# The state-space stage of a hybrid decoder layer: column and row groups on the matrix engine, decay rows by DMA

### What does this kernel compute?

```python
acum = jnp.cumsum(dt * a, axis=2)
seg = acum[:, :, :, None] - acum[:, :, None, :]
decay = jnp.exp(jnp.where(causal, seg, -jnp.inf))
cb = jnp.einsum('bcign,bcjgn->bcijg', cm, bm)
m = cb[..., None] * decay * dt[:, :, None]
y = jnp.einsum('bcijgk,bcjgkp->bcigkp', m, x)
w_end = jnp.exp(acum[:, :, -1:] - acum) * dt
local = jnp.einsum('bclgn,bclgk,bclgkp->bcgkpn', bm, w_end, x)
chunk_decay = jnp.exp(acum[:, :, -1])
# scan over chunks: s <- chunk_decay * s + local; s_prev is s before the chunk
y = y + jnp.einsum('bclgn,bcgkpn->bclgkp', cm, s_prev) * jnp.exp(acum)[..., None]
```

### What was edited?

Decay sums are transposed once (bank 6), stored as rows in DRAM, and each head's row is read back broadcast to all partitions (`load_decay`). The samples' state term becomes four products of 32 columns each in four column groups; VectorE picks each sample's own block out of them (`picked`, `ysamp`), and a matmul with `unstack` adds it to y. The samples' update is two matmuls on rows 0 to 31 and 32 to 63. VectorE scales and adds each sample's state in one operation. The output matmuls alternate between the two heads. The gate block is computed in two halves, the next pair's transposes come between them, and the gate blocks alternate between banks 4 and 5. The stage's loops are unrolled on all engines, and GpSimd has no part in it. The core of the diff:

```diff
 # SyncE
+            def load_decay(c):
+                for h in range(2):
+                    sp.dma_start(spread[h][:], act_d[2 * c + h:2 * c + h + 1, 0:T].broadcast_to([P, T])).then_inc(
+                        bc_loaded[h], 16)
...
             for c in range(KC):
-                sp.wait_ge(bank_free[2], use("ssd", 2, c + c // 4 + 1))
+                if c + 1 < KC:
+                    sp.wait_ge(S["exp_ready"], c + 1)
+                    load_decay(c + 1)
+                sp.wait_ge(bank_free[2], use("ssd", 2, c))
...
 # GpSimd
-            with gp.Fori(0, G) as g:
-                for k in range(4):
...
-                    gp.tensor_tensor(s0[:, par], s0[:, par], bc(dec, P), ALU.mult).then_inc(S["scaled"], 1)
...
 # ScalarE
+            for c in range(KC):
+                if c:
+                    ac.wait_ge(bank_ready[7], use("ssd", 7, c - 1))
+                for h in range(2):
+                    ac.wait_ge(bc_loaded[h], 16 * (c + 1))
+                    ins = ac.activation(cs[:, h], spread[h][:, P:T], ACT.Exp)
+                ins.then_inc(S["cs_exp"], 1)
+                ac.wait_ge(S["seg_ready"], c + 1)
+                ac.activation(mt[:, :, 0:NP], mt[:, :, 0:NP], ACT.Exp)
+                ac.activation(mt[0:NS, :, NP:T], mt[0:NS, :, NP:T], ACT.Exp).then_inc(S["exp_ready"], 1)
+                ac.wait_ge(bank_ready[2], use("ssd", 2, c))
+                if c:
+                    ac.wait_ge(S["sf_out"], 16 * c)
+                ac.activation(s1T, bank[2][:, 0:P], ACT.Copy)
+                ac.activation(sfin, bank[2][:, P:2 * P], ACT.Copy).then_inc(bank_free[2], 1)
+                if c + 1 < KC:
+                    turned_state(c + 1)
+                b = 4 + c % 2
+                ac.wait_ge(bank_ready[b], use("ssd", b, c // 2))
+                ac.wait_ge(S["y_done"], c + 1)
+                ac.activation(vb[:, c], bank[b][:, 0:T], ACT.Copy).then_inc(bank_free[b], 1)
...
 # TensorE, before the stage
+            fill("acT", 6)
+            pe.wait_ge(bank_free[7], use("cum", 7))
+            for q, (t0, rows) in enumerate(TOK):
+                nc.tensor.transpose(bank[6][0:H, t0:t0 + rows], nacum[0:rows, q], ident[0:rows, 0:rows])
...
 # TensorE, the stage
-                        for h in range(2):
-                            pe.wait_ge(S["ud_ready"], of(g, 16, 4 * k + 2 * h + 2))
-                            pe.wait_ge(bank_free[5 + h], of(g, 4, use("ssd", 5 + h) - 1 + k))
-                            nc.tensor.matmul(bank[5 + h][:, 0:NP], ones[:], ud[h][:, 0:NP], start=True, stop=True)
-                            nc.tensor.matmul(bank[5 + h][:, NP:T], ones[0:NS, :], ud[h][0:NS, NP:T],
-                                             start=True, stop=True).then_inc(bank_ready[5 + h], 1)
...
-                            for b in range(NB):
-                                mm = nc.tensor.matmul(y[:, NP + NL * b:NP + NL * (b + 1)], s0T[:, b, hc],
-                                                      cs[:, h, P + NL * b:P + NL * (b + 1)], start=False,
-                                                      stop=True, skip_group_check=True)
...
+            group_products(0)
+            group_tokens(0)
+            to_tokens(0)
+            for c in range(KC):
+                g, k = c // 4, c % 4
+                pe.wait_ge(S["xw_ready"], c + 1)
+                pe.wait_ge(S["bexp_ready"], g + 1)
+                for r in range(2):
+                    pe.wait_ge(bank_free[r], use("ssd", r, 2 * c + 1) - 1)
+                    nc.tensor.matmul(bank[r][:], xw[NS * r:NS * (r + 1), 3], bexp[NS * r:NS * (r + 1)], start=True,
+                                     stop=True).then_inc(bank_ready[r], 1)
+                pe.wait_ge(bank_free[2], use("ssd", 2, c) - 1)
...
+                gate_columns(c, 0)
+                pe.wait_ge(S["cs_ready"], c + 1)
+                pe.wait_ge(bank_free[2], use("ssd", 2, c))
+                for h in range(2):
+                    for r in range(2):
+                        q = 2 * h + r
+                        mm = nc.tensor.matmul(bank[2][NS * q:NS * (q + 1), 2 * P:2 * P + 4 * HD], cs[:, h, P:P + NS],
+                                              s0T[:, 4 * r:4 * r + 4, HD * h:HD * (h + 1)], start=True, stop=True)
+                mm.then_inc(S["samp_ready"], 1)
+                if c + 1 < KC:
+                    to_tokens(c + 1)
...
+                gate_columns(c, 1).then_inc(bank_ready[4 + c % 2], 1)
+                pe.wait_ge(S["m_ready"], c + 1)
+                pe.wait_ge(S["ysamp_ready"], c + 1)
+                pe.wait_ge(bank_free[7], use("ssd", 7, c) - 1)
+                hcs = [slice(HD * h, HD * (h + 1)) for h in range(2)]
+                for h, hc in enumerate(hcs):
+                    nc.tensor.matmul(bank[7][hc, 0:P], xdt[:, 0, hc], mt[:, h, 0:P], start=True, stop=True)
...
+                for h, hc in enumerate(hcs):
+                    mm = nc.tensor.matmul(bank[7][hc, NP:T], ysamp[hc], unstack[hc], start=False, stop=True)
+                mm.then_inc(bank_ready[7], 1)
...
 # VectorE, for each pair: skip_and_gate(c - 1), then
+                for h in range(2):
+                    ve.wait_ge(bc_loaded[h], 16 * (c + 1))
+                    for q, (t0, rows) in enumerate(TOK):
+                        ins = ve.tensor_scalar(mt[0:rows, h, t0:t0 + rows], spread[h][0:rows, t0:t0 + rows],
+                                               nacum[0:rows, q, 2 * c + h:2 * c + h + 1], 0.0, ALU.add, ALU.min)
+                ins.then_inc(S["seg_ready"], 1)
...
+                for r in range(2):
+                    ve.wait_ge(bank_ready[r], use("ssd", r, 2 * c + 1))
+                    for n in range(4):
+                        s_ = s0[:, par, 4 * r + n]
+                        ins = ve.scalar_tensor_tensor(out=s_, in0=s_, scalar=dec[:, c, 4 * r + n:4 * r + n + 1],
+                                                      in1=bank[r][:, P * n:P * (n + 1)], op0=ALU.mult, op1=ALU.add)
+                    ins.then_inc(bank_free[r], 1)
+                ve.wait_ge(S["cs_exp"], c + 1)
+                ve.tensor_tensor(cs[:], cs[:], xbcT[:, KC + G + g, P:T].unsqueeze(1).broadcast_to([P, 2, P + NS]),
+                                 ALU.mult).then_inc(S["cs_ready"], 1)
+                ve.wait_ge(S["exp_ready"], c + 1)
...
+                ve.wait_ge(S["samp_ready"], c + 1)
+                dve.link(ve, ve.tensor_tensor(picked, bank[2][:, 2 * P:2 * P + 4 * HD].rearrange("p (b q) -> p b q", b=4),
+                                              bc(seqpart[:], HD), ALU.mult))
+                ve.tensor_reduce(ysamp, picked.rearrange("p b q -> p q b"), AX_X, ALU.add).then_inc(S["ysamp_ready"], 1)
+                if c + 1 < KC:
+                    weighted_tokens(c + 1)
```

More of the change, by code:

```diff
@@ L154, in hybrid_step @@
         dtA = sb("dtA", [P, 3, H])
-        acum = sb("acum", [P, 3, H])
+        nacum = sb("nacum", [P, 3, H])
+        seqpart = sb("seqpart", [P, 4])
+        unstack = sb("unstack", [P, NS])
         wend = sb("wend", [P, 4, H])
@@ L216, in hybrid_step @@
         s0T = carve(t, NB, P); t += NB * P
[L217 to L220, removed]
+        bexp = carve(t, 4, P); t += 4 * P
         btok = carve(t, 3, P); t += 3 * P
         cbm = carve(t, 3, P); t += 3 * P
+        xdt = carve(t, 3, P); t += 3 * P
+        xw = carve(t, 4, P); t += 4 * P
         mt = carve(t, 2, T); t += 2 * T
         cs = carve(t, 2, P + NS); t += 2 * (P + NS)
-        xw = carve(t, 4, P); t += 4 * P
+        dec = carve(t, KC, NB); t += KC * NB
         s1T = carve(t, P); t += P
         sfin = carve(t, P); t += P
-        dax = carve(t, P); t += P
-        dec = carve(t, NB); t += NB
-        ud = [stat, rs]
+        ysamp = carve(t, HD); t += HD
+        picked = carve(t, 4, HD); t += 4 * HD
+        assert t <= TMP + 6862
+        spread = [stat, rs]
+        stack = carve(TMP + 5800, P)
+        seqsum = carve(TMP + 5800 + P, H)
+        acT, decT = stat[0:H], rs[0:H, 0:NB]
         hs = carve(0, KC, STAGED)
@@ L308, in hybrid_step @@
         st_out = [sem(f"st_out{p}") for p in range(2)]
+        bc_loaded = [sem(f"bc_loaded{h}") for h in range(2)]
         w_ada = a["w_ada"][0].rearrange("(k p) n -> p k n", p=P)
@@ L462, in _ @@
                     load_state(1)
+                    sp.wait_ge(S["dec_loaded"], 32)
+                    load_decay(0)
                 slot_used("z2", "pppp", 0, u)
@@ L841, in z2_unit @@
                 z2_silu(i, n)
             walk("z2", None, z2_unit)
[L846 to L875, removed]
@@ new lines, in turned_state @@
+            def turned_state(c):
+                for b in range(2):
+                    ac.wait_ge(bank_ready[b], use("ssd", b, 2 * c))
+                    ac.activation(s0T[:, 4 * b:4 * b + 4], bank[b][:].rearrange("p (b n) -> p b n", b=4),
+                                  ACT.Copy).then_inc(bank_free[b], 1)
+            ac.wait_ge(S["dec_loaded"], 32)
+            ac.activation(dec, dec, ACT.Exp).then_inc(S["a_exp"], 1)
```

(127 more changed lines are left out.)

207 lines of the change are left out of this document (50 added, 157 removed).

### What did one profiled run look like?

The page is one execution under the profiler, slowest core; times in us unless marked ns, Lnnn a source line. Parts: engine busy times, 40 slices in busy tenths (PEclk is TensorE's granted clock), DMA queues, the critical chain, the costliest instruction groups (busy, mean ns, idle before and its releaser), DMA issues.

```text
span 2324.2 us, 33799 instructions
## 1 busy us (share of the span) xinstructions
PE 2075.9 (89%) x13361; PEld 1554.1 (67%) x13361; DVE 664.5 (29%) x1662; ACT 332.3 (14%) x795; POOL 86.0 (4%) x147
## 2 busy tenths in 40 slices
PE   5789999999999999999999999999977777777881
PEld 3357777777777777777777776777766555545560
DVE  3018778831020133403323323110042111111105
ACT  2320010112120100011211213000131000000112
POOL 0000000000000000001111210000000000000000
PEclk9689999999999999998778779999968999999995
DMA  8995666475736443452324326445657999999994
GB/s 238 344 327 173 190 197 196 151 226 158 245 114 208 155 130 123 144 160 85 93 82 123 95 74 219 145 141 185 202 207 288 427 427 428 426 428 427 425 422 147
DMA packets 327647, 521.54 MB, mean 224 GB/s; under 512 B 14861, under 2 KB 304453, under 8 KB 308549
## 3 DMA queue, kind: packets, MB, share of 16 engines
q1 hardware_dynamic: 316493, 485.70, 59.4%
q10 hardware_dynamic: 9570, 22.64, 2.7%
q0 software_dynamic: 1472, 11.67, 1.3%
HBM read 488.21 MB, written 33.48 MB: 224 GB/s over the span
## 4 chain that ended last, share of the span: by engine, by line
PE 76%; DMA 14%; SPq 4%; DVE 3%; issue 1%; ACT 1%; ACTq 0%; DVEq 0%; POOL 0%; POOLq 0%
PE bank L1060 46%; DMA ring<-in_w_exp_down 7%; PE bank L1231 6%; DMA ring<-in_w_exp_up 5%; PE bank L1350 5%; SPq L386 4%; PE bank L1362 3%; PE bank L1067 2%; PE bank L1261 2%; PE bank L1082 1%; PE bank L1247 1%; PE bank L1217 1%; PE bank L1223 1%; DMA ring<-in_w_ada 1%; DMA ring<-in_w_exp_gate 1%
## 5 line engine op out<-in xcount | busy, mean ns | idle before, releaser
L1060 PE MATMUL bank<-hT,ring 128*128 128x288 f32 x2816 | 693.3, 408 | 3.1 <-DVE hT L1500 3.1
L1060 PEld LDWEIGHTS bank<-hT,ring 128*128 128x128 f32 x2816 | 535.1, 191 | 155.0 <-issue 9.7
L1060 PE MATMUL bank<-work,ring 128*128 128x288 f32 x1536 | 378.7, 408 | 3.9 <-DVEq L1758 2.4
L1060 PEld LDWEIGHTS bank<-work,ring 128*128 128x128 f32 x1536 | 291.3, 191 | 87.4 <-issue 3.4
L1350 PE MATMUL bank<-ring,hT 128*64 128x128 f32 x4096 | 240.8, 276 | 48.0 <-DMA ring<-in_w_exp_gate 23.0
L1350 PEld LDWEIGHTS bank<-ring,hT 128*64 128x64 f32 x4096 | 227.1, 139 | 74.1 <-issue 45.7
L1362 PE MATMUL bank<-ring,work 128*64 128x512 f32 x512 | 133.5, 670 | 54.0 <-DMA ring<-in_w_exp_down 53.2
L1067 PE MATMUL bank<-ring,work 128*9 128x256 f32 x1536 | 111.2, 440 | 27.8 <-DMA ring<-in_w_ada 24.7
L1231 PE MATMUL bank<-hT,ring 128*128 128x288 f32 x512 | 135.5, 425 | 0.0
L711 ACT ACTIVATE work<-bank 9x256 f32<-9x256 f32 x192 | 71.9, 375 | 430.4 <-PE bank L1067 428.6
L1362 PEld LDWEIGHTS bank<-ring,work 128*64 128x64 f32 x512 | 38.4, 151 | 127.4 <-issue 68.4
(11 more groups left out here) (334 smaller groups left out, 1462.1 us busy)
## 6 DMA issues: line engine op xcount, KB each, us to landing
ring<-in_w_in SPq DMA_DIRECT2D x52, 2048.0 KB, 8.9
ring<-in_w_ada SPq DMA_DIRECT2D x48, 2048.0 KB, 10.8
ring<-in_w_exp_gate SPq DMA_DIRECT2D x32, 2048.0 KB, 17.0
ring<-in_w_exp_up SPq DMA_DIRECT2D x32, 2048.0 KB, 16.9
ring<-in_w_exp_down SPq DMA_DIRECT2D x32, 2048.0 KB, 17.8
ring<-in_w_conf_out SPq DMA_DIRECT2D x8, 2048.0 KB, 11.4
ring<-in_w_ssd_out SPq DMA_DIRECT2D x8, 2048.0 KB, 8.8
ring<-in_w_o SPq DMA_DIRECT2D x8, 2048.0 KB, 8.4
```

The source lines that it names most:

```text
L1060: mm = nc.tensor.matmul(bank[b][:, 0:T], ring[:, s, kk, j * P:(j + 1) * P], rhs[:, kk], start=(kk == 0), stop=(kk == KC - 1))
```

### How fast was the old version?

| | us |
|---|---|
| median of 3 runs | 2333.31 |
| lowest, highest | 2328.95, 2348.52 |
| the profiled execution's own time | 2325.97 |
| span of the profile | 2324.2 |
| TensorE busy in the span | 2075.9 (89%) |
| VectorE, ScalarE, GpSimd busy | 664.5, 332.3, 86.0 |

### What was expected?

The prediction took the matrix engine to bound the state-space stage. Savings of 101 us and some 10 more, less 15 us of waits, gave net about 95 us: 2240 us, range 2205 to 2285.

### Did it help?

New time over old: 0.9549, so faster.

| | us |
|---|---|
| changed kernel, median of 4 runs (lowest, highest) | 2231.76 (2228.85, 2232.95) |
| kernel before, median of 4 runs (lowest, highest) | 2334.88 (2328.95, 2348.52) |
| ratio, 95% interval | 0.9549 (0.9506 to 0.9592) |
| profiled executions, before and after | 2325.97 and 2231.97 |

The change takes 103 us between the medians and 94 us between the two profiled executions. The state-space stage, from the first group product to the last output record on TensorE, runs from 1041.0 to 1395.4 us before (354.4 us) and from 1049.1 to 1303.2 us after (254.1 us), so it loses 100.3 us. It starts 8.0 us later. In 4.3 of these TensorE works on and waits for the transposed decay sums: from the cumulated sums to the next projection go 7.5 us, 3.2 before. The rest arises ahead of the sums, and no run bears on it. What follows the stage differs by 2 us.

A forecast was written before the change was run, and what follows sets the result against it.

The forecast's parts named there:

- the samples' term: State-space stage: 51.3 us of matmuls become four products in four column groups plus a fold, about 15 us; 37 us go.
- the stop for the decay sums: Before the state-space stage: a stop for transposing the decays once, counted within the 15 us of new waits.
- the matrix engine bounds the stage: State-space stage: matrix engine busy 339.8 of 344 us, so only what shortens its stream counts.
- The broadcasts by ones: State-space stage: matmuls against ones that spread the decay rows go to DMA, about 29 us.
- the updates in row groups: State-space stage: the two update matmuls, 29.4 us, may overlap in two row groups: 15 us.
- the alternating heads: State-space stage: output products alternate between column halves, about 20 us.
- small parts: State-space stage: some 10 us more for the small decay products and the loop's refill.
- New waits: State-space stage: new waits against the gain, 15 us in all, with the stop for transposing the decays.
- state loads behind 2 MB weight loads: State-space stage: states and decay rows queue behind 2 MB weight loads, part of the 15 us.
- VectorE was feared to deliver the decayed C: State-space stage: VectorE must deliver it about 6.5 us into a pair, just when the matrix engine asks for it.

### Why the prediction came out right, and which terms did not

The forecast was 2240 us, 95 us less than before; measured were 2231.76 us and 103 us less. The main cause is TensorE's granted clock in the state-space stage, which rose from 0.81 to 0.94 of full speed, together with the end of the samples' narrow matmuls (one product of 4 columns for each head and sample); the low clock had cost some 61 us, as is worked out below. Leaving only them out of the kernel before gave 2238.52 against 2320.84 us, 82 us less, at a clock of 1.00. They do not lower the clock by themselves: with all other steps of the change made and the narrow matmuls kept, the kernel took 2240.51 us, 80 us less, at a clock of 0.93. A clock that falls in nearly every pair was seen only where they stand in the old order of work, and the change takes away both.

The sum hit the time by luck, as three errors cancelled: the samples' term brought 75 us instead of 37, the other steps 54 instead of 74, and waits and the stop for the decay sums cost 33 instead of 15.

- That the matrix engine bounds the stage held for the kernel before: it idled for 4 of 344 us there, and its stream decided the time. For the changed kernel it did not hold: 30.3 us of dead matrix work cost 3.2 us there.
- The samples' state term was put at 37 us, from 52 us of narrow records less 15 for their replacement. This is the term that was mis-sized. At the full clock the same 512 records were busy for 29.1 us and the replacement (products in column groups and the fold) for 10.2 + 4.9 us, so 14 us go by work; exchanging the two in the changed kernel with an undivided gate block measured 14.4 us. In the kernel before, however, the stage lost 90 us without them: 29 us of their own and, as the difference, 61 us because everything ran at the full clock; the time that it had spent at the lower level, 131 us, allows for up to 65. The forecast read busy times as work and never asked at which clock they had been taken; the transposes, which it didn't count, fell from 29.5 to 17.5 us without being touched. The Trainium skill (TensorE: Matmul & The Clock Gate, section "Part 1: The HAM clock gate") ascribes the half rate to an idle engine. Here the engine was busy by its records for 340 of 344 us and stood at the lower level for 38% of the time, so here the measurement differs from that, and decides.
- The broadcasts by ones (29 us), the updates in row groups (15), the alternating heads (20) and small parts (10) made 74 us. From the kernel before without narrow matmuls (stage 264.4 us) to the changed one with the state loads ahead of the weights (225.3 us), both at a clock of 1.00, go 39 us, and with the 15 us of new products that is 54 us. Counted in these two traces from each record's start to the next one's, the broadcasts made 30 us, the updates 13, the output products 16 and the small decay products 4. That is 63 us of the 74; against them stands work that the sum did not list, above all a second copy of the samples' tokens for the second row group, 6 us. The mechanism was right, the sum 20 us too large.
- New waits, with the stop for the decay sums, were put at 15 us, and state loads behind 2 MB weight loads were named as one. That was the right wait and half its size: with the state loads issued ahead of the weights the stage took 225.3 instead of 254.1 us, 28.8 us less. 16.5 us of them are waits in seven pairs; the rest goes with the clock, which fell at five of the seven and is 1.00 without them. The queue was not all of it: the loads were also issued late, in one pair 7.7 us after the store of the states instead of 3.5 us, as SyncE first waited for the gate block. The stop for the decay sums cost 4.3 us more, outside the stage.
- VectorE was feared to deliver the decayed C, which the samples' products need, too late. It came 0.5 us ahead of its use in the pair looked at, and TensorE shows no wait for it in the stage.

In the stage, then: 61 us by the clock, 29 by the narrow matmuls' own work, 39 by the other steps net of new products, less 29 given to the state loads: 100 us. These shares must add up, as they are differences along one chain of kernels; in another order of the steps they would come out otherwise, as the 9 us of the narrow matmuls in the changed kernel show.

What stays open is why narrow matmuls bring the clock down in the stream before and not in the changed one: put back there they cost 9 us with the gate block divided (12 us of the stage) and 14 us with it undivided, and the clock stayed at 0.93 and 0.98. With the updates, the output products and the broadcasts put back as well, the kernel took 2294.19 us, and the clock fell in four places of sixteen pairs only.

### What carries over to other kernels?

Read the granted clock next to each busy time before adding busy times up: a stage whose engine is "always busy" can stand at half clock for a third of its time, and whether it does can hang on a small group of tiny matmuls and on the order of work around them. Once the engine that bounds a stage gets faster, look at which transfer is issued behind which, and behind which wait: here moving one load ahead of another and of the wait before it was worth 28.8 us of the stage. Dead work added to a stream is a cheap test of whether that stream still sets the time: 30.3 us of it cost 3.2 us.

### What was not expected of the hardware?

- The clock fell to 1.2 GHz with TensorE's records without gaps, in nearly every pair of the kernel before, while 4-column matmuls ran; 512 of these records took 52.0 us there and 29.1 us in the changed stream, where the clock did not fall with them.
- A wait of 2.8 us for a state load was followed by nearly 7 us at the lower level; the clock fell at five of seven such waits, and in the kernel where none was left it stayed at 1.00.
- Adding 30.3 us of matmuls against ones that nobody needed brought the clock of the stage from 0.94 to 1.00; of the waits for states 0.9 of 16.5 us were left.
